# Rotary attention scores as pairs of 64-row products in a hybrid decoder layer

### What does this kernel compute?

```python
q = (rmsnorm(c_q, q_norm_g) @ w_uq).reshape(B, S, 16, 192)
q_nope, q_pe = split(q, [128]);  q_pe = apply_rope(q_pe, cos, sin)
k_nope, v    = split((rmsnorm(c_kv, kv_norm_g) @ w_ukv).reshape(B, S, 16, 256), [128])
k_pe = apply_rope(k_rope, cos, sin)          # 64 channels, shared by the heads
s = (q_nope . k_nope + q_pe . k_pe) * 192 ** -0.5
p = softmax(where(causal, s, -1e30));  o = p @ v

def apply_rope(t, cos, sin):
    t1, t2 = split(t, 2)
    return concat([t1 * cos - t2 * sin, t2 * cos + t1 * sin])
```

### What does the change do?

The rotary products of two steps are emitted together, ahead of the plain products of both. Each uses 64 rows: even key blocks take the rows 0 to 63 of key and query, odd ones the rows 64 to 127, into neighbouring PSUM banks. For this, the cosine and the sine half of the rotary query are added beforehand, and the sum is written to both halves of the rows. All four score banks are used by one such pair of steps. Fillers and the products with the values alternate within the pair; the query's fillers are mixed with those of keys and values; the transpose of a finished head part uses the bank of its own sums in place of a filler bank. Outside attention, the scaling of one weight moves by one tile, and the order of gates, memory values and query weights in the memory stage changes, with a longer ring of weight buffers.

```diff
+    rt1 = v2(143, 512, F32)
+    place("rt1", 143, 2)
...
     def emit_qr(hd, hs, b):
-        sc.add("dve", lambda h: h.scalar_tensor_tensor(out=qr[hd % 2][:, hs], in0=ps[:, b, :], scalar=QSC, in1=Tq[:, hs], op0=ALU.mult, op1=ALU.mult),
-               reads=pregs(b, 1) + ("Tq0", "Tq1"), writes=(("qr", hd % 2, hs.start),))
+        o = qr[hd % 2]
+        n = hs.start
+        sc.add("dve", lambda h: h.scalar_tensor_tensor(out=rt1[0:64, :], in0=ps[64:128, b, :], scalar=QSC, in1=Tq[64:128, hs], op0=ALU.mult, op1=ALU.mult),
+               reads=pregs(b, 1) + ("Tq1",), writes=("rt1",))
+        sc.add("dve", lambda h: h.scalar_tensor_tensor(out=ps[0:64, b, :], in0=ps[0:64, b, :], scalar=QSC, in1=Tq[0:64, hs], op0=ALU.mult, op1=ALU.mult),
+               reads=pregs(b, 1) + ("Tq0",), writes=pregs(b, 1))
+        for p0 in (0, 64):
+            sc.add("dve", lambda h, p0=p0: h.tensor_tensor(out=o[p0:p0 + 64, hs], in0=ps[0:64, b, :], in1=rt1[0:64, :], op=ALU.add),
+                   reads=("rt1",) + pregs(b, 1), writes=(("qr", hd % 2, n),))
...
+    def emit_qk2(pair_):
+        for s in pair_:
+            s["sb"] = 2 * rot("sb", 2)
+
+        def fn(h):
+            for s in pair_:
+                sb, n, c0, c1 = s["sb"], s["n"], s["jl"] * 128, (s["jb"] + 1) * 128
+                r_ = qr[s["hd"] % 2]
+                for i, ke in enumerate(s["kes"]):
+                    for r in range(2):
+                        kb = ke + r
+                        h.matmul(ps[:, sb + r, i * n:(i + 1) * n], kpe2[r * 64:r * 64 + 64, kb * 128:(kb + 1) * 128],
+                                 r_[r * 64:r * 64 + 64, c0:c1], start=(i == 0), stop=False, skip_group_check=True)
+            ins = None
+            for s in pair_:
+                sb, n, c0, c1 = s["sb"], s["n"], s["jl"] * 128, (s["jb"] + 1) * 128
+                q_ = qn[s["hd"] % 2]
+                for i, ke in enumerate(s["kes"]):
+                    for r in range(2):
+                        kb = ke + r
+                        ins = h.matmul(ps[:, sb + r, i * n:(i + 1) * n], kT[:, kb * 128:(kb + 1) * 128], q_[:, c0:c1],
+                                       start=False, stop=True, skip_group_check=True)
+            return ins
...
+        sc.add("pe", fn, reads=tuple(rd), writes=tuple(q for s in pair_ for q in pregs(s["sb"])))
...
         def tr():
-            b = 4 + rot("eb", 2)
+            b = ob
...
         if u == 0:
             tile_main(0)
-            scale_w(range(16), wcq, "wcQ")
...
+        if u == 1:
+            scale_w(range(16), wcq, "wcQ")
...
+    for i in range(8):
+        pl_z += [PC["memv"] + 2 * i, PC["zm"] + i, PC["memv"] + 2 * i + 1]
+    pl_z += [PC["qm"] + i for i in range(16)] + [PC["zm"] + 8 + i for i in range(8)]
...
-    wsz = WStream("wz", RING, pl_z)
+    wsz = WStream("wz", RING + (153, 157, 161), pl_z)
...
+    def mixed(hd, wh, wr):
+        a = q_units(hd, wh, wr)
+        out = []
+        for t in range(6):
+            out += a[2 * t:2 * t + 2] + tile_units(t, wh, wr)
+        return out
...
+    pairs = [(all_steps[q], all_steps[q + 1]) for q in range(0, len(all_steps), 2)]
+    emit_qk2(pairs[0])
+    for s in pairs[0]:
+        emit_exp(s)
+    for pi_, pr in enumerate(pairs):
+        if pi_ + 1 < len(pairs):
+            emit_qk2(pairs[pi_ + 1])
+            for s in pairs[pi_ + 1]:
+                emit_exp(s)
+        for s in pr:
+            emit_min(s)
+        for s in pr:
...
+                fill = mixed(hd + 1, whn, wrn)
...
+            goal = min(len(fill), -(-len(fill) * (i - base + 1) // span_))
+            while done < goal:
+                fill[done]()
+                done += 1
...
             ob = emit_pv(s)
...
+    for c in range(8):
+        mem_v(2 * c)
+        gate_m(c)
+        mem_v(2 * c + 1)
+    wsq = wsz
...
         mem_sums(hm, absorb_units(hm + 2) if hm < 2 else [])
+        if hm >= 2:
+            for c in range(4 * hm, 4 * hm + 4):
+                gate_m(c)
         if hm < 3:
             mem_scores(hm + 1)
         mem_values(hm)
```

More of the change, by code:

```diff
@@ L795, in emit_qk @@
                writes=pregs(sb))
+    def emit_qk2(pair_):
[20 more added lines that the diff above has]
+            return ins
+        rd = {}
+        for s in pair_:
+            for ke in s["kes"]:
+                rd[("kT", ke // 4)] = rd[("kpe2", ke // 4)] = None
+            for o in (0, 512):
+                rd[("qn", s["hd"] % 2, o)] = rd[("qr", s["hd"] % 2, o)] = None
+        sc.add("pe", fn, reads=tuple(rd), writes=tuple(q for s in pair_ for q in pregs(s["sb"])))
     def emit_exp(s):
@@ L900, in build @@
     HT = tuple(("hT", k) for k in range(16))
-    STG_KB = [32 + 4 * i for i in range(8)] + [137, 141]
+    STG_KB = [32 + 4 * i for i in range(8)] + [137, 137]
     stg = [v2(kb, 1024, F32) for kb in STG_KB]
@@ L920, in build @@
             pl_z += [PC["memk"] + 2 * (c - 4), PC["memk"] + 2 * (c - 4) + 1]
-    pl_z += [q for c in range(16) for q in (PC["zm"] + c, PC["memv"] + c)]
+    for i in range(8):
+        pl_z += [PC["memv"] + 2 * i, PC["zm"] + i, PC["memv"] + 2 * i + 1]
+    pl_z += [PC["qm"] + i for i in range(16)] + [PC["zm"] + 8 + i for i in range(8)]
     RING = (181, 185, 16, 20, 24, 28)
-    wsz = WStream("wz", RING, pl_z)
+    wsz = WStream("wz", RING + (153, 157, 161), pl_z)
     memn = v3(189, 16, 256)
@@ L948, in build @@
         place(("ym", k), 32 + 2 * k, 2)
-    pend = {}
[L951 to L997, removed]
@@ new lines, in mixed @@
+    def mixed(hd, wh, wr):
[4 more added lines that the diff above has]
+        return out
+    pend = {}
+    pairs = [(all_steps[q], all_steps[q + 1]) for q in range(0, len(all_steps), 2)]
[10 more added lines that the diff above has]
+        for s in pr:
+            i, hd = s["i"], s["hd"]
+            if i == n_ab and hd + 1 < NHEAD:
+                whn, wrn = head_weights()
+                fill = mixed(hd + 1, whn, wrn)
+                done, span_, base = 0, n_c, n_ab
+            elif i == 0:
+                if hd > 0:
+                    fill = []
+                    for t in range(6, 16):
+                        fill += tile_units(t, whn, wrn)
+                done, span_, base = 0, n_ab - 1, 0
+            if hd == NHEAD - 1:
+                if i == 0:
+                    wsz.prefetch(2)
+                if i == n_ab:
+                    for k in range(8, 16):
+                        load_stg(k)
+                    wsz.prefetch(6)
+                    sc.dma("pool", lambda h, sem: h.dma_start(out=v2(189, 4096), in_=memT[:, :]).then_inc(sem, 16), "memn", 1, writes=("memn",))
+                if i >= n_ab + 5 and i - n_ab - 5 < 8:
+                    scale_stg(8 + i - n_ab - 5)
+            if hd == 0 and i >= 4 and i < 12:
+                sl = slice((i - 4) * 128, (i - 3) * 128)
+                sc.add("dve", lambda h, sl=sl: h.reciprocal(out=rstd_o[:, sl], in_=rstd_o[:, sl]), reads=("rstd_o",), writes=("rstd_o",))
+            if 1 <= hd < 9:
+                if i == 0:
+                    load_stg(hd - 1)
+                if i == n_ab:
+                    scale_stg(hd - 1)
+            goal = min(len(fill), -(-len(fill) * (i - base + 1) // span_))
+            while done < goal:
+                fill[done]()
+                done += 1
+            if i == per_head - 1:
+                fill, done = [], 0
+            if s is pr[0] and pi_ in pend:
+                for un in pend.pop(pi_):
+                    un()
@@ L998, in build @@
             ob = emit_pv(s)
             if s["last"]:
-                pend[g + 2] = emit_final(s, ob)
+                pend.setdefault(pi_ + 1, []).append(emit_final(s, ob))
     for g in sorted(pend):
-        pend[g]()
+        for un in pend[g]:
+            un()
     def next_pair():
@@ L1062, in build, with gate_m, mem_v @@
     vbank = 6
-    for c in range(16):
+    def gate_m(c):
         b = proj(wsz, hT, HT)
-        sc.add("act", lambda h, b=b, c=c: h.activation(out=ym[:, c, :], in_=pair(b), func=AF.Silu), reads=pregs(b), writes=(("ym", c),))
+        sc.add("act", lambda h: h.activation(out=ym[:, c, :], in_=pair(b), func=AF.Silu), reads=pregs(b), writes=(("ym", c),))
+    def mem_v(c):
         grp, kq = c // 4, c % 4
@@ L1068, in build, with mm_vm @@
         w3 = w.rearrange("p (k c) -> p k c", k=4)
-        def mm_vm(h, w3=w3, kq=kq):
+        def mm_vm(h):
             ins = None
@@ L1079, in build @@
             for mb in range(2):
-                sc.add("dve", lambda h, mb=mb, grp=grp: h.tensor_copy(out=vm[:, mb, grp * 512:(grp + 1) * 512], in_=ps[:, 6 + mb, :]),
+                sc.add("dve", lambda h, mb=mb: h.tensor_copy(out=vm[:, mb, grp * 512:(grp + 1) * 512], in_=ps[:, 6 + mb, :]),
                        reads=pregs(6 + mb, 1), writes=("vm",))
-    wsq = WStream("wq", (153, 157, 161) + RING[0:6], [PC["qm"] + i for i in range(16)])
-    wsq.prefetch()
+    for c in range(8):
[3 more added lines that the diff above has]
+    wsq = wsz
     def absorb_units(hm):
```

### What did one profiled run look like?

One profiled execution on the slowest core, in us unless ns is written; L12 is line 12 of the kernel. 1 busy time (PEld: TensorE's weight loads), 2 busy tenths in 40 slices (PEclk: granted clock), 3 DMA queues, 4 the chain that ended last, 5 costly groups with the idle time before them and its releaser, 6 DMA issues.

```text
span 3278.9 us, 61372 instructions; the slowest of 8 cores (3270.1 to 3278.9 us)
## 1 busy us (share of the span) xinstructions
PE 3123.8 (95%) x24986; PEld 1925.3 (59%) x25408; DVE 1183.4 (36%) x2246; ACT 1017.3 (31%) x1208; POOL 154.0 (5%) x292
## 2 busy tenths in 40 slices
PE   5999999999999999999999999889999999999998
PEld 2555577777777777777785544434444444444443
DVE  5444454444444444444442001535233111111115
ACT  3565444444444444444442111112111000000012
POOL 1000000000000000000000111000000000000010
PEclk8999999999999999999999999999999999999999
DMA  9555300000000000000035777345443444444484
GB/s 160 97 92 94 65 8 15 14 14 15 14 14 8 8 8 8 8 8 8 2 79 102 129 120 131 62 73 82 87 83 65 78 77 77 76 74 78 77 173 154
DMA packets 49811, 208.08 MB, mean 63 GB/s; under 512 B 5888, under 2 KB 6016, under 8 KB 46336
## 3 DMA queue, kind: packets, MB, share of 16 engines
q0 software_dynamic: 41472, 174.15, 31.4%
q1 hardware_dynamic: 8064, 29.99, 2.9%
HBM read 369.85 MB, written 8.39 MB: 115 GB/s over the span
## 4 chain that ended last, share of the span: by engine, by line
PE 89%; DVE 5%; issue 3%; ACT 2%; DMA 1%; another core or an unknown queue 0%; DVEq 0%; POOL 0%; SPq 0%; ACTq 0%; POOLq 0%
PE ps L312 24%; PE ps L1335 10%; PE ps L826 8%; PE ps L784 7%; PE ps L790 7%; PE ps L760 7%; PE ps L740 6%; PE ps L517 4%; PE ps L1212 3%; PE ps L1387 3%; PE ps L1124 2%; PE ps L711 1%; DMA AR<-xaT 1%; PE ps L1027 1%; PE ps L1074 1%
## 5 line engine op out<-in xcount | busy, mean ns | idle before, releaser
L802 ACT ACTIVATE AR<-ps 128x768 bf16<-128x768 f32 (+1 forms) x656 | 603.6, 920 | 705.0 <-PE ps L790 631.0
L312 PE MATMUL ps<-AR 128*128 128x512 bf16 x3506 | 782.7, 380 | 4.5 <-issue 0.4
L312 PEld LDWEIGHTS ps<-AR 128*128 128x128 bf16 x3584 | 350.5, 98 | 419.5 <-issue 2.5
L826 PE MATMUL ps<-AR 128*128 128x129 bf16 x4608 | 373.0, 220 | 2.8 <-DVE AR L811 2.7
L784 PE MATMUL ps<-AR 128*128 128x256 bf16 (+2 forms) x2176 | 358.5, 279 | 1.8 <-DVE AR L726 0.9
L790 PE MATMUL ps<-AR 128*128 128x256 bf16 (+2 forms) x2176 | 358.4, 279 | 0.0
L826 PEld LDWEIGHTS ps<-AR 128*128 128x128 bf16 x4608 | 303.5, 98 | 66.2 <-issue 3.1
L1335 PE MATMUL ps<-AR 128*128 128x512 bf16 x1505 | 339.5, 381 | 1.6
L760 PE MATMUL ps<-AR 128*128 128x128 bf16 x4096 | 290.0, 220 | 18.4 <-DVE AR L744 14.2
L760 PEld LDWEIGHTS ps<-AR 128*128 128x128 bf16 x4096 | 259.0, 98 | 70.9 <-issue 27.7
L517 PE MATMUL ps<-AR 128*128 128x512 bf16 x964 | 261.8, 396 | 20.1 <-DMA AR<-xaT 20.1
(11 more groups left out here) (157 smaller groups left out, 2300.6 us busy)
## 6 DMA issues: line engine op xcount, KB each, us to landing
AR<-wts POOLq DMA_DIRECT2D x256, 512.0 KB, 5.5
AR<-xaT POOLq DMA_DIRECT2D x14, 2048.0 KB, 15.8
AR<-xoT SPq DMA_DIRECT2D x16, 512.0 KB, 4.4
AR<-xo SPq DMA_DIRECT2D x8, 1024.0 KB, 8.8
y<-AR SPq DMA_DIRECT2D x16, 512.0 KB, 4.1
AR<-xaT POOLq DMA_DIRECT2D x8, 512.0 KB, 32.4
AR<-rows SPq DMA_DIRECT2D x12, 256.0 KB, 5.4
AR<-wcA POOLq DMA_DIRECT2D x4, 576.0 KB, 18.4
```

The source lines that it names most:

```text
L312: ins = h.matmul(ps[:, out_pair_b + half, :], w3[:, k, :], act3(k)[:, half * 512:(half + 1) * 512], start=(k == 0), stop=(k == 15))
L802: sc.add("act", lambda h: h.activation(out=pT[pt][:, :, 0:w], in_=ps[:, sb:sb + 2, 0:w], func=AF.Exp), reads=pregs(sb), writes=(("pT", pt),))
L826: ins = h.matmul(ps[:, ob, o:o + 129], pT[pt][:, r, i * n + (j - s["jl"]) * 128:i * n + (j - s["jl"] + 1) * 128], vaug[:, kb, :], start=(k ...
```

### How long did it take before?

| | |
|---|---|
| time, median of 3 runs | 3295.29 us (3280.91 to 3638.53) |
| the profiled execution's own time | 3280.55 us |
| its span (slowest core; the cores lie between 3270.1 and 3278.9) | 3278.9 us |
| TensorE products busy | 3123.8 us, 95% |
| weight loads busy (beside the products) | 1925.3 us, 59% |
| VectorE busy | 1183.4 us, 36% |
| ScalarE busy | 1017.3 us, 31% |
| chain that ended last, TensorE's share | 89% |
| granted TensorE clock, mean | 0.986 |

### Did it help?

The edit saved 1.1% of the run time.

The changed kernel took 3257.98 us (median of 4 runs) beside 3295.62 us (median of 4 runs) for the kernel before. The ratio is 0.9886 with a 95% interval from 0.9838 to 0.9935, so it is faster by 1.1%, within 2%. In both sets one run in which the cores of a die ran at a lower clock lies far above the others (3661.88 and 3638.53 us); the ratio leaves these out. The profiled execution took 3250.82 us, its slowest core 3249.0 us. That is 29.9 us under the span of before; both traces are of core 6.

The account below looks back on a forecast made before the run. TensorE's order of work was taken to set the time in attention, some 1,440 us. The terms summed as 3281 - 105 + 66 + 20 - 14 + 9 - 10 - 8 = 3239 us; forecast 3238 us, range 3165 to 3315 us.

Parts of the forecast that it names:

- That two tiles overlap: Attention's rotary products, about 250 us: two 64-row tiles side by side save at most 125 us, counted as 105.
- The price of changing between 64 and 128 rows: Attention on TensorE: 656 changes each expose part of the 0.16 us tail, say 0.1 us, adding 66 us.
- The longer preparation of the query: Attention's rotary query: four VectorE operations instead of one, 66 us in all, about 20 us reaching TensorE as waits.
- The reordering of fillers and banks: Attention: mixed fillers remove the present 14.2 us wait, counted as 14 us gained.
- waits for exponentials in the last head: Last attention head, without fillers: TensorE waits some 9 us for exponentials, counted as added time.
- The moves outside attention: Weight scaling moved, perhaps 10 us gained, and gates moved into the memory stage, perhaps 8 us gained.
- Moving the weight scaling: Outside attention: moving the scaling gains perhaps 10 us of its 16.4 us wait.
- The strongest case for a slower kernel: Attention: tiles don't overlap, or each change costs 0.26 us, 170 us in all; either gives about 3340 us.

### Why was the prediction right, and which terms were off?

The prediction, 3238 us with a range from 3165 to 3315, was right in direction and in size: the measured median was 3257.98 us against 3295.62, a ratio of 0.9886, and the profiled execution took 3250.82 us beside 3280.55.

The main cause: rotary products in pairs of 64-row tiles run two at a time. With the rotary products alone put back to 128 rows the attention stage grew from 1290.4 to 1347.5 us and the kernel took 3308.36 us, more than the kernel before (3280.33 us beside it). So the pairs bring 57 us net, and the rest of the change loses about half of that again. Step by step, attention takes 1319.5 us before, 1311.7 us with the reordering alone, 1249.8 us with the pairs as well while the two halves of the rotary query are not yet added, and 1290.4 us with the four VectorE operations that add them.

- **That two tiles overlap** was assumed, since no row of the trace before could show it. It holds fully: eight 256-column products, which took 0.11 us each, take 0.54 us, of which 0.10 is the change between 64-row and 128-row products. With all of them in the rows 0 to 63, where no two can run side by side, attention took 1409.2 us, 118.8 us more. The prediction worked out 125 us as the most that pairs could save and counted 105; the bound was the better number.
- **The price of changing between 64 and 128 rows** was put at 0.1 us each, 66 us in all, from the 0.16 us tail behind the last product of a group. The trace shows 0.10 us, and with all rotary products in the rows 0 to 63 attention is 61.7 us longer than with 128-row products, for 656 changes. This term was right. It also takes half of the saving, and it is per change: scoring two steps between changes, not one, keeps it at 656.
- **The longer preparation of the query** was the term sized too small. The prediction let about 20 of the 66 us of added VectorE work reach TensorE. With the single operation of before in its place (the two halves of the rotary query not added), attention was 40.6 us shorter and the kernel took 3215.32 us; between the two kernels with 128-row products the same exchange is worth 35.8 us. The waits were well guessed, 23.0 us. What was left out is what follows a wait: behind six of seven waits of 2.0 us the products ran at half the clock for about 3.5 us, and the granted clock from 410 to 500 us was 0.92 in place of 1.00 before, together about 16 us by an estimate from the clock rows. A wait of this length does not always bring a fall: with all rotary products in the rows 0 to 63 there are seven such waits too, 13.9 us in all, and falls behind five of them. The waits of 2.0 us are for a bank of a filler (a projection between the steps) that the four VectorE operations still read. They stand in every second head, where fillers follow one another without the next scores between them; in the other heads the scores cover the four operations and 0.5 us are left.
- **The reordering of fillers and banks** (the key, value and query projections between the steps, and the PSUM banks that they go through) was put at 14 us gained, less 9 us of waits for exponentials in the last head. Alone it makes attention 7.8 us shorter (1311.7 against 1319.5 us), near the 5 us counted, but both parts were sized too small: 36.1 us of waits at fillers went, and 21.2 us of waits for exponentials came, in every head and not in the last alone. The 14.9 us between the two are about twice what attention gained; where the rest went was not traced. The last head, which has no fillers, waits as forecast: six times 1.15 to 1.31 us between 1,679 and 1,699 us, 7.7 us in all.
- **The moves outside attention** were counted at 18 us and brought about 1. Moving the weight scaling, counted at 10 us, removed no wait: the 16.4 us at the start became 16.6 us behind another VectorE operation. The step that failed was to take the operation that the profile names for the cause. What ended the wait was the load of the third tile of tokens, which landed at 76.4 us before and at 74.7 us after; the first recorded product of the tile started 0.7 us later in both. On four cores of the two kernels this landing varies from 72.9 to 76.4 us, so the 1.3 us by which the first query projection starts earlier are no more than that variation. In the memory stage the wait of 7.0 us for a reciprocal went, but memory values placed back to back wait 5.4 us for their banks; the stretch is 2.2 us shorter.

So the sum came out near in part by luck, because the terms missed in opposite directions: pairs 57 us net where 39 were counted, the chain of VectorE operations 36 to 41 us of loss where 20 were, the moves outside 1 us of gain where 18 were. The strongest case for a slower kernel, that tiles don't overlap or that a change costs 0.26 us, is refuted: with the products kept from overlapping the kernel took 3379.68 us, and a change costs 0.10 us in the trace.

### What carries over to other kernels?

A contraction of at most 64 rows is worth splitting into row tiles if many of the products stand together: here two tiles at a time halved the products' time, against 0.2 us for each change into the mode and back, so a group has to save more than that. The operand's preparation belongs in the sum with everything that a wait sets off, the lower clock behind it too: a 2.1 us longer chain on an engine that is 38% busy cost as much as two thirds of what the pairs gained. Before moving the operation that a wait names, look up when the data that the waiting instruction reads had landed; the operation named may have ended at that moment by chance.

### What was not expected of the hardware?

- After a wait of 1.99 us TensorE's granted clock fell to half, for about 3.5 us, in the middle of a stage at full clock. Six of the seven waits of 2.0 us in the changed kernel were followed by such a fall, the first was not; the waits of before at the same fillers, 0.9 us at most, left the clock at 1.00 from 500 to 1,500 us.
- A VectorE operation on 64 partitions costs as much as one on 128: 0.69 us for 64x512 out of PSUM, as for the 128x512 copy, and 0.68 us for each of the two additions. Halving the partitions halved nothing, which is why four operations in place of one cost 2.1 us.
- The two tiles do not slow each other by anything that shows: the two products of a pair start 3 to 4 ns apart, and the next pair 0.11 us later, the time that a single product took before.
